# Seven-product groups: three and five over the pairs of down projections, and one in all ten later passes of gate and up

**Profiler page.** One profiled execution on the slowest core, in us unless ns is written; L12 is line 12 of the kernel. 1 busy time (PEld: TensorE's weight loads), 2 busy tenths in 40 slices (PEclk: granted clock), 3 DMA queues, 4 the chain that ended last, 5 costly groups with the idle time before them and its releaser, 6 DMA issues.

```text
span 1860.1 us, 22976 instructions
## 1 busy us (share of the span) xinstructions
PE 1841.0 (99%) x8466; PEld 1513.1 (81%) x8466; DVE 1457.8 (78%) x1652; ACT 1002.9 (54%) x1305; POOL 113.8 (6%) x162
## 2 busy tenths in 40 slices
PE   9999999999999999999999999999999999999998
PEld 7888888888877878888888888888888887787886
DVE  6888888865798788777896788888887479978765
ACT  6555555544555556555555645555554455555663
POOL 1000000000000001013551100000000000000010
PEclk9999999999999999999999999999999999999999
DMA  6866666666566665655556566766666666666654
GB/s 228 260 213 205 202 197 213 212 207 215 197 209 198 202 201 170 194 177 160 157 177 201 167 220 213 225 208 215 194 205 180 218 210 200 204 212 199 203 188 145
DMA packets 214153, 372.04 MB, mean 200 GB/s; under 512 B 16592, under 2 KB 41632, under 8 KB 213664
## 3 DMA queue, kind: packets, MB, share of 16 engines
q1 hardware_dynamic: 192560, 358.79, 61.2%
q10 hardware_dynamic: 21488, 11.86, 2.2%
HBM read 358.01 MB, written 2.10 MB: 194 GB/s over the span
## 4 chain that ended last, share of the span: by engine, by line
PE 89%; DVE 7%; DMA 3%; ACT 1%; issue 0%; POOL 0%; SPq 0%; DVEq 0%; POOLq 0%; ACTq 0%
PE bank L759 24%; PE bank L761 24%; PE bank L760 24%; PE bank L745 4%; PE bank L743 4%; PE bank L744 4%; DVE w_rest L1726 4%; DMA branch<-in_w_ffn_down 3%; PE bank L1132 1%; PE bank L865 1%; PE bank L1161 1%; DVE branch L1732 1%; PE bank L1143 1%; DVE branch L1735 0%; DVE branch L1734 0%; DVE w_rest L1713 0%
## 5 line engine op out<-in xcount | busy, mean ns | idle before, releaser
L759 PE MATMUL bank<-w_high,x_high 128*128 128x512 f32 (+1 forms) x1656 | 646.5, 390 | 1.0 <-DVE x_rest L2236 0.2
L761 PE MATMUL bank<-w_high,x_rest 128*128 128x512 f32 (+1 forms) x1656 | 641.5, 387 | 0.0
L760 PE MATMUL bank<-w_rest,x_high 128*128 128x512 f32 (+1 forms) x1656 | 641.0, 387 | 0.0
L1713 DVE TENSOR_TENSOR w_rest<-raw,w_high 128x1024 fp32r<-128x1024 f32 x230 | 282.8, 1237 | 141.0 <-ACT w_high L1275 139.7
L759 PEld LDWEIGHTS bank<-w_high,x_high 128*128 128x128 f32 x1656 | 311.1, 188 | 65.9 <-issue 2.6
L761 PEld LDWEIGHTS bank<-w_high,x_rest 128*128 128x128 f32 x1656 | 311.0, 188 | 64.0
L1408 ACT CAST w_high<-raw 128x1024 fp32r<-128x1024 f32 x224 | 235.8, 1053 | 234.5 <-PE bank L761 156.1
L1275 ACT CAST w_high<-raw 128x1024 fp32r<-128x1024 f32 x230 | 239.7, 1051 | 225.6 <-PE bank L761 192.6
L760 PEld LDWEIGHTS bank<-w_rest,x_high 128*128 128x128 f32 x1656 | 311.2, 188 | 61.6
L1897 DVE TENSOR_TENSOR w_rest<-raw,w_high 128x1024 fp32r<-128x1024 f32 x224 | 269.3, 1220 | 81.9 <-ACT w_high L1408 80.9
L1293 ACT CAST w_high<-raw 128x1024 fp32r<-128x1024 f32 x136 | 141.9, 1051 | 115.7 <-PE bank L761 102.9
(11 more groups left out here) (244 smaller groups left out, 2108.4 us busy)
## 6 DMA issues: line engine op xcount, KB each, us to landing
raw<-in_w_ffn_up SPq DMA_DIRECT2D x160, 512.0 KB, 4.7
raw<-in_w_ffn_gate SPq DMA_DIRECT2D x158, 512.0 KB, 4.5
raw<-in_w_ffn_down SPq DMA_DIRECT2D x144, 512.0 KB, 5.0
raw<-in_w_qkv SPq DMA_DIRECT2D x68, 512.0 KB, 3.9
raw<-in_w_o SPq DMA_DIRECT2D x32, 512.0 KB, 4.6
raw<-in_w_ple_gate SPq DMA_DIRECT2D x32, 512.0 KB, 4.6
branch<-in_w_ffn_down SPq DMA_DIRECT2D x30, 512.0 KB, 5.8
mix_chain<-in_w_ffn_gate SPq DMA_DIRECT2D x16, 512.0 KB, 5.1
```

The costliest lines, as they stand in the source:

```text
L759: nc.tensor.matmul(o[:, 0:width], xh, wh, start=first and c == 0, stop=False, skip_group_check=go_on)
L760: nc.tensor.matmul(o[:, 0:width], xh, wr, start=False, stop=False, skip_group_check=go_on)
L761: ins = nc.tensor.matmul(o[:, 0:width], xr, wh, start=False, stop=last and c == chunks - 1, skip_group_check=go_on)
L1713: nc.vector.tensor_tensor(to_rest, raw[:, k], to_high.bitcast(F32), ALU.subtract).then_inc(w_rest_done, 1)
```

**Old kernel.**

- Median of 3 runs: 1862.52 us (1861.68 to 1863.32)
- Profiled execution: own time, span: 1861.87 us, 1860.1 us
- TensorE (PE) busy: 1841.0 us, 99% of the span
- VectorE (DVE) busy: 1457.8 us, 78%
- ScalarE (ACT) busy: 1002.9 us, 54%
- DMA: 372.04 MB, mean 200 GB/s
- Granted TensorE clock, mean: 0.998
- Chain that ended last: PE 89%, DVE 7%, DMA 3%, ACT 1%

**Computes.**

```python
def swiglu(x, w_gate, w_up, w_down):
    return (jax.nn.silu(x @ w_gate) * (x @ w_up)) @ w_down
...
f = swiglu(rmsnorm(h, g_ffn1_pre[i]), w_ffn1_gate[i], w_ffn1_up[i], w_ffn1_down[i])
h = h + 0.5 * rmsnorm(f, g_ffn1_post[i])
...
f = swiglu(rmsnorm(h, g_ffn2_pre[i]), w_ffn2_gate[i], w_ffn2_up[i], w_ffn2_down[i])
```

**Modification.** The down projections' two pairs have three and five groups instead of four and four, each pair with its own order of slots. In the first pair a group has five whole slots among or behind its products; in the second pair the first group has four and the others three. A fifth set of activation mixes is formed in the second pair, into the place of the first set. Gate and up have a group in passes 1 to 10 instead of 1 to 8; the hardware loop over the last two passes is gone. One chain tile of gate and up now lies in another buffer, and its second chain tile is reloaded after the even accumulators of the pass before were corrected.

```diff
-    GROUPS = 4
+    GROUPS = [3, 5]
...
         own = [(kind, None, i) for kind in ("b11", "sum1", "b22", "sum3", "sum2", "b21", "sum4")]
-        return inner[0:1] + own[0:1] + inner[1:2] + own[1:3] + inner[2:3] + own[3:6] + inner[3:4] + own[6:]
-
-    MIX_FROM, MIX_TO = 1, FB - 2
+        if len(inner) == 3:
+            return inner[0:1] + own[0:1] + inner[1:2] + own[1:6] + inner[2:3] + own[6:]
+        return inner[0:1] + own[0:1] + inner[1:2] + own[1:3] + inner[2:3] + own[3:6] + inner[3:4] + own[6:] + inner[4:]
+
+    MIX_FROM, MIX_TO = 1, FB
...
-    G0 = 2 * GROUPS
-    PAIR_ORDER = (plains(0, G0, G0 + 5) + group(0, plains(0, G0 + 5, G0 + 9)) + group(1, plains(1, G0, G0 + 4))
-                  + group(2, plains(0, G0 + 9, G0 + 11) + plains(1, G0 + 4, G0 + 6))
-                  + group(3, plains(1, G0 + 6, G0 + 10)) + plains(0, G0 + 11, FS) + plains(1, G0 + 10, FS))
+    SPLIT = [2 * groups for groups in GROUPS]
+    E0, E1 = SPLIT
+    PAIR_ORDER = [
+        plains(0, E0, E0 + 4) + group(0, plains(0, E0 + 4, E0 + 9)) + group(1, plains(0, E0 + 9, E0 + 11) + plains(1, E0, E0 + 3))
+        + group(2, plains(1, E0 + 3, E0 + 8)) + plains(1, E0 + 8, FS - 4) + plains(0, E0 + 11, FS) + plains(1, FS - 4, FS),
+        plains(0, E1, E1 + 2) + group(0, plains(0, E1 + 2, E1 + 6)) + group(1, plains(0, E1 + 6, E1 + 8) + plains(1, E1, E1 + 1))
+        + group(2, plains(1, E1 + 1, E1 + 4)) + group(3, plains(0, E1 + 8, E1 + 9) + plains(1, E1 + 4, E1 + 6))
+        + group(4, plains(1, E1 + 6, E1 + 8) + plains(0, E1 + 9, E1 + 10)) + plains(0, E1 + 10, FS) + plains(1, E1 + 8, FS)]
...
-    COMBINE_AT = [0] + [at - 5 for at in GROUP_AT[1:]]
-    T_FIX, T_EVEN, T_ODD = GROUP_END[-1], GROUP_END[-1] + 3, PAIR_OPS - 1
+    COMBINE_AT = [{0: 0, GROUP_AT[0][1] - 5: 1, GROUP_AT[0][2] - 5: 2, GROUP_END[0][2] + 1: 3}, {GROUP_END[1][1]: 4}]
...
-        mix_chain = [sb("mix_chain0", [P, CPS, NB]), sb("mix_chain1", [P, CPS, NB])]
+        mix_chain = [gain_row, sb("mix_chain1", [P, CPS, NB])]
...
-                    if i > MIX_FROM:
-                        sp.wait_ge(w_rest_done, n0 + ffn_at(i - 1) + MIX_PLACE["sum3" if b else "sum4"] + 1)
+                    if i > MIX_FROM and b:
+                        sp.wait_ge(mix_even_fixed, f * (MIX_TO - MIX_FROM) + i - MIX_FROM)
+                    elif i > MIX_FROM:
+                        sp.wait_ge(w_rest_done, n0 + ffn_at(i - 1) + MIX_PLACE["sum4"] + 1)
...
-                n1 = n0 + len(FFN_OPS) - 2 * KS * MIX_TO
-                with pe.Fori(MIX_TO, FB) as i:
...
-                def combine(i):
+                def combine(j, i):
 
                     chunks = slice(CB * i, CB * i + CB)
+                    whole, mixed = (whole_late, mixed_late) if j else (whole_early, mixed_early)
                     dve.wait_ge(moved_rest, f * MOVED + i + 1)
+                    if j:
+                        dve.wait_ge(w_used, n0 + PAIR_AT[1] + GROUP_END[1][1] + 1)
...
-                        if j == 0 and t in COMBINE_AT:
-                            combine(COMBINE_AT.index(t))
-                        if j == 0 and t - 2 in COMBINE_AT:
-                            combine_rest(COMBINE_AT.index(t - 2))
+                        if t in COMBINE_AT[j]:
+                            combine(j, COMBINE_AT[j][t])
+                        if t - 2 in COMBINE_AT[j]:
+                            combine_rest(j, COMBINE_AT[j][t - 2])
```

More of the change, by code:

```diff
@@ L112, in layer_program @@
[L112 to L117, removed]
-    SUM_AT = {"sum1": 1, "sum3": 2, "sum2": 3, "sum4": 4}
-    def after_op(t):
-        return min(u for r, u in enumerate(RING_OPS) if r >= RING and RING_OPS[r - RING] >= t)
@@ L132, in layer_program @@
-    LAG = (PAIR_OPS - PAIR_RING) * (NBD // 2)
+    assert len(FFN_RING) % RING == 0 and 2 * len(FFN_OPS) % RING == 0
+    SPLIT = [2 * groups for groups in GROUPS]
[6 more added lines that the diff above has]
+        + group(4, plains(1, E1 + 6, E1 + 8) + plains(0, E1 + 9, E1 + 10)) + plains(0, E1 + 10, FS) + plains(1, E1 + 8, FS)]
@@ new lines, in layer_program @@
+    PAIRS_OF = range(NBD // 2)
+    PAIR_OPS = [len(order) for order in PAIR_ORDER]
+    PAIR_AT = [0, PAIR_OPS[0]]
+    DOWN_OPS = sum(PAIR_OPS)
+    RING_AT = [[sum(kind in RING_KINDS for kind, _, _ in PAIR_ORDER[j][:t]) for t in range(PAIR_OPS[j] + 1)] for j in PAIRS_OF]
+    RING_START = [0, RING_AT[0][-1]]
+    RING_OPS = [[t for t in range(PAIR_OPS[j]) if PAIR_ORDER[j][t][0] in RING_KINDS] for j in PAIRS_OF]
+    PLACE = [{item: t for t, item in enumerate(PAIR_ORDER[j])} for j in PAIRS_OF]
@@ new lines, in layer_program, with after_op @@
+    GROUP_AT = [[PLACE[j]["b11", None, i] for i in range(GROUPS[j])] for j in PAIRS_OF]
+    GROUP_END = [[PLACE[j]["sum4", None, i] for i in range(GROUPS[j])] for j in PAIRS_OF]
+    GROUPS_AT = [0, GROUPS[0]]
+    ALL_GROUPS = sum(GROUPS)
+    SUM_AT = {"sum1": 1, "sum3": 2, "sum2": 3, "sum4": 4}
+    def after_op(j, t):
+        return min(u for r, u in enumerate(RING_OPS[j]) if r >= RING and RING_OPS[j][r - RING] >= t)
+    CHAIN_AT = [[[RING_OPS[0][2 * RING - 1]] * 2], [[RING_OPS[1][RING - 1]] * 2]]
@@ new lines, in layer_program @@
+    for j in PAIRS_OF:
+        for i in range(1, GROUPS[j]):
+            CHAIN_AT[j].append([after_op(j, PLACE[j][end, None, i - 1]) for end in ("sum3", "sum4")])
+    FIRST_OF = [["row", 1, 0], [0, 1, 0, 1, 0]]
+    SECOND_OF = [[1, 0, 1], [1, 0, 1, 0, 1]]
+    COMBINE_AT = [{0: 0, GROUP_AT[0][1] - 5: 1, GROUP_AT[0][2] - 5: 2, GROUP_END[0][2] + 1: 3}, {GROUP_END[1][1]: 4}]
+    ODD_STOP = FS - 5
+    T_FIX = [max(PLACE[j]["plain", 1, ODD_STOP], PLACE[j]["sum2", None, GROUPS[j] - 1]) for j in PAIRS_OF]
@@ new lines, in layer_program @@
+    T_EVEN, T_ODD = [PLACE[j]["plain", 0, FS - 1] for j in PAIRS_OF], [PAIR_OPS[j] - 1 for j in PAIRS_OF]
+    EARLY_FREE = max(GROUP_END[1][-1], max(t for t, (kind, _, i) in enumerate(PAIR_ORDER[1]) if kind == "plain" and i < 16))
+    LAG = DOWN_OPS - RING_START[1] - RING_AT[1][-1]
+    assert DOWN_OPS % RING == 0 and LAG % RING == 0 and all(sorted(item[1:] for item in PAIR_ORDER[j] if item[0] == "plain") == [
+        (w, i) for w in range(2) for i in range(SPLIT[j], FS)] for j in PAIRS_OF)
@@ L172, in layer_program @@
     U_PLE = U_P + 1
[L173 removed]
+    T_TURN_P = PLACE[1]["plain", 1, FS - 4]
     UW = NB // BPB
@@ L283, in layer_program @@
         after_x = where[0]
-        where[0] = x_at
+        where[0] = x_at + CB * S * 4
         fix_late = sb("fix_late", [P, 2, 2, NB], line=LINE)
@@ L299, in chain @@
             return branch[:, b, j * CPS * NB:(j + 1) * CPS * NB].rearrange("p (c n) -> p c n", c=CPS)
-        whole = branch[:, 0, CPS * NB:2 * CPS * NB].rearrange("p (c s) -> p c s", c=CB)
-        mixed = branch[:, 1, CPS * NB:2 * CPS * NB].rearrange("p (m c n) -> p m c n", m=4, c=CPS)
+        whole_early = branch[:, 0, CPS * NB:2 * CPS * NB].rearrange("p (c s) -> p c s", c=CB)
+        mixed_early = branch[:, 1, CPS * NB:2 * CPS * NB].rearrange("p (m c n) -> p m c n", m=4, c=CPS)
         fix_early = branch[:, :, CPS * NB:2 * CPS * NB].rearrange("p t (a n) -> p t a n", a=2)
@@ L323, in layer_program @@
         assert turns_to <= nc.sbuf_usable_end
-        MIX_CHUNK = CB * MIX_TO - CB
-        where[0] = turns_from + MIX_CHUNK * 4 * S
+        where[0] = turns_from + FC * 4 * S
+        whole_late = sb("whole_late", [P, CB, S])
+        mixed_late = sb("mixed_late", [P, 4, CPS, P])
+        where[0] = turns_from + CB * (FB - 2) * 4 * S
         mix_high = sb("mix_high", [P, CB, S], F32R)
-        mix_chain = [sb("mix_chain0", [P, CPS, NB]), sb("mix_chain1", [P, CPS, NB])]
+        mix_parts = sb("mix_parts", [P, 4, CPS, P])
+        where[0] = turns_from + CB * (FB - 1) * 4 * S
+        mix_chain = [gain_row, sb("mix_chain1", [P, CPS, NB])]
         assert where[0] <= turns_from + FC * 4 * S
-        where[0] = turns_from + (FC + MIX_CHUNK) * 4 * S
+        where[0] = turns_from + (FC + CB * (FB - 2)) * 4 * S
         mix_rest = sb("mix_rest", [P, CB, S], F32R)
         mix_whole = sb("mix_whole", [P, CB, S])
-        mix_parts = sb("mix_parts", [P, 4, CPS, P])
         mix_first, mix_below = (mix_whole[:, a:a + CPS, :].rearrange("p c s -> p (c s)") for a in (0, CPS))
@@ L442, in slot @@
         def slot(n, k):
-            return (early_high[:, k], early_rest[:, k]) if early(n) else (w_high[:, k], w_rest[:, k])
+            if early(n):
+                return early_high[:, k], early_rest[:, k]
+            at = n % RING if isinstance(n, int) else k
+            return w_high[:, at], w_rest[:, at]
         pair_bank, o_bank, head_bank = bank[6], bank[7], bank[4:6]
@@ L479, in load_block @@
                     load(n + s, (k0 + s) % RING, v[:, chunks * s:chunks * s + chunks, bass.ds(col, width)])
[L481 to L492, removed]
             def ffn(n0, wg, wu, f, s0=0):
@@ L511, in ffn @@
                     kind, which, s, i = FFN_OPS[q]
[L512 to L515, removed]
```

(127 more changed lines are left out.)

77 lines of the change are left out of this document (25 added, 52 removed).

**Predicted.** The prediction took TensorE to bound the kernel where the change acts, with VectorE's recurrence stalling it in the second pair. Its terms, -5.4 - 5.4 + 17 = +6 us, gave 1868 us, range 1855 to 1877.

**Effect.** The edit cost 0.56% of the run time.

The kernel became slower. Over four runs each, the median went from 1862.82 us (1861.68 to 1863.32) to 1873.62 us (1872.24 to 1875.16): a ratio of 1.0056, 95% interval 1.0044 to 1.0068, or 10.8 us. The profiled execution took 1873.34 us.

The account below looks back on a forecast made before the run.

Parts of the forecast that it names:

- Four new groups in gate and up: Two more grouped passes in each feed-forward's gate and up: each group saves six matmuls, 1.36 us, about 5.4 us in all.
- The first pair gets rid of its stalls: Down projections, first pair: five whole slots between products remove most TensorE idling, about 2.7 us per feed-forward, 5.4 in all.
- The second pair, +17 us: Down projections, second pair: five groups with shorter TensorE work stall on VectorE's recurrence, 8.5 us lost per pair, 17 in all.
- VectorE's part of the cycle: Second pair: VectorE's recurrence from chain sum to chain sum, reload included, falls from 20.8 to 19.6 us, against TensorE's 17.6.
- the fifth mixes: Second pair: one sum and one remainder at 1.22 us each and four quarter-size operations add about 4 us to VectorE.
- The reload: Second pair: the DMA reloading the chain between the last remainder (sum4) and next chain sum, within the 19.6 us cycle.
- the four slots of lead: Second pair: the ring of four slots hides perhaps 1.5 of the 10 us from three cycles and the mixes.
- the other outcome: Faster if the reload lands some 2 us sooner or the ring's lead absorbs the shorter groups: about 1853 us; chance 0.27.
- The forecast's own gains: The two gains, in gate and up and in the down projections' first pair: -5.4 us each.

**Why the prediction was right in its mechanism and short in its size.**

The forecast was 1868 us, slower, in a range of 1855 to 1877; the measured time was 1873.62 us against 1862.82 before, 10.8 us more where about 6 were forecast. The main cause is the one it named. In the second pair of column blocks of each down projection, five groups with three whole slots in most of them give TensorE 17.6 us of work per group (78 matmuls at 0.226 us). VectorE's cycle beside it runs over the reload of a chain tile, one of the two tiles in which it forms the sums of weights, and that tile is free only when the group's last remainder (weights less their rounded part) is made. The cycle took 19.6 to 20.8 us, and 24.4 or 25.1 us where the fifth set of mixes falls into it. With a third chain tile, so that the reload starts earlier, and with the same work and the same bytes (only the loads of the gains moved as well), the kernel took 1852.51 us: 21.1 us less, of which 20.8 lie in the two second pairs by the traces.

Point by point:

- Four new groups in gate and up at 1.36 us each, -5.4 us. Right in kind and a little large: by milestones of the two traces (the VectorE products that close gate and up and each column block) the stages that hold them shrank by 2.9 and 1.7 us, 4.6 in all, and with the down projections put back to four and four groups the kernel took 1858.94 us, 4.0 us less than before. In the first feed-forward TensorE had no idle time in the two passes with new groups (82.00 of 82 us busy). In the second it waited once for VectorE there, 0.6 us, and that is where most of the difference lies.
- The first pair gets rid of its stalls, -5.4 us. The mechanism was right: TensorE's idle time of 1.1 and 1.8 us went to nothing. The pair shrank only by 1.6 and 2.3 us, 3.9 in all, because it has a group fewer, which is six matmuls, 1.36 us, more work for TensorE. The fifth group of the second pair gives these 1.36 us back; the forecast let the two cancel and booked neither. With them, the stalls were worth 3.0 and 3.7 us, 6.6 in all, near the idle time of the kernel before in these pairs (2.9 and 3.6 us).
- The second pair, +17 us. The mechanism was right and the size too small: it grew by 10.3 and 9.7 us, 20.0 in all, although its fifth group saves 1.36 us each time, so the stalls cost 11.7 and 11.1 us, 22.7 in all. VectorE's part of the cycle was forecast well (19.6 less the assumed 5.8 us of reload is 13.8; from the first sum at 620.05 to the end of the remainder at 633.99 it was 13.9), and so were the fifth mixes (2.84 us from 644.10 and a remainder of 1.14 us, 4.0 in all). The steps that failed in size are two. The reload was taken as 5.8 us from one row of before; from the end of the remainder to the first sum it took 6.6, 7.2 and 5.8 us in the first feed-forward and 6.9, 6.5 and 5.6 in the second, where three reloads of the kernel before took 5.6, 5.8 and 6.3. Three cycles therefore exceeded TensorE's work by 12.5 us (65.4 - 52.9) and by 11.8 us where 10 were forecast. And the four slots of lead were to hide 1.5 us of it; by these numbers they hid about 0.8 (an estimate). Why the reloads took longer than before is not shown by any run.
- The condition for the other outcome was that the reload comes sooner. That is just what the third tile did, and the forecast's time for that case was 1853 us; 1852.51 us was measured. The forecast's own gains would give 1862.5 - 10.8 = 1851.7 us there, so the closeness to 1853 is in part luck.

In sum, the milestones moved by -4.6 us in gate and up, -6.6 by the first pair's stalls and +22.7 by the second pair's, +11.5 together; the forecast had -5.4, -5.4 and +17. Its error is in the stalls of the second pair, 5.7 us too few.

Of the loss in the second pairs, forming the fifth set of mixes is the smaller part: without it the kernel took 1865.44 us, 8.2 us less, where the forecast had about 4 us in each feed-forward. With the reload out of the way the same mixes can cost little, since a cycle of VectorE then has room for most of them (20.1 us for the cycle that holds them, 18.3 and 17.6 for the others, against 17.6 of TensorE), and TensorE was idle for only 1.4 us from 620 to 690 us.

The Trainium skill, page "SBUF — State Buffer", section "The DMA setup-cost knee", fits a transfer as about 2 us and its bytes at 436 GB/s, with a note that the fit is an approximation and overstates the penalty at mid sizes; for 512 KB that would be an estimate of 3.2 us. The trace does not agree for this kernel: the 512 KB reloads of the down projection have a median of 5.7 us from issue to landing, among other transfers on the same engines.

The Trainium skill, page "Trainium Kernel Development and Optimization", section "Performance Expectations", calls the busy time of matmuls a bad metric for the distance from the roofline, because matmuls are pipelined. No run here measures that distance, but the traces show a weakness of the same kind: the same 8442 matmuls are 1840.1 us busy in the changed kernel and 1833.1 us with the third chain tile, so 7.0 of the 21.0 us between the two spans (1871.5 and 1850.5 us) lie inside the busy time.

**What to carry to other kernels.**

When a change takes work from the bound engine, look for the recurrence beside it that has not got shorter: here the cycle was operations on VectorE, then a reload into the tile just freed. Compare the two cycle times group by group, and not the busy shares: a VectorE busy 35.5 of 40 us beside a TensorE busy 34.5 of 40 was here the mark of two engines waiting in turn. One more buffer, taken from a tile that was idle in that stretch, took the reload's wait out of the cycle and turned a loss of 10.8 us into a gain of 10.5.

**What the runs showed of the hardware.**

A wait costs TensorE somewhat more than the idle time that the profile prints. In the timeline of the changed kernel the first matmul after a wait lasts 0.50 us instead of 0.39, and the next starts 0.34 us later instead of 0.23:

```profile
656.58 0.39 PE L752 MATMUL bank<-w_high,h_rest 128*128 128x512 f32 x1
657.36 0.50 PE L766 MATMUL bank<-w_high,h_high 128*128 128x512 f32 x1 [0.39 <-DVE w_rest L1716]
657.70 0.39 PE L767 MATMUL bank<-w_rest,h_high 128*128 128x512 f32 x1
```

From 656.58 to 657.36 is 0.78 us where 0.23 is usual: 0.55 us lost at a start, and 0.11 at the next, for a printed wait of 0.39 us. That is 0.27 us more than printed, and the waits printed as 0.60 us at 653.96 and 1.29 us at 1692.03 cost 0.27 us more than that too. These sums use the starts alone, since the ends of matmuls, the 0.50 us too, are modelled in the profile.

In the second pair of the second feed-forward's down projection a stall was followed by a lower clock. In windows of 2 us of the changed kernel (start:end, length, then busy us and count of TensorE, its weight loads, VectorE, ScalarE and GpSimd; the column before the last two is the granted clock):

```profile
1681.00:1683.00 2.00, 0.41 (x2) 0.00 (x0) 2.00 (x2) 0.79 (x1) 0.00 (x0) 1.00 0.10 38
1683.00:1685.00 2.00, 1.64 (x6) 1.32 (x7) 2.00 (x3) 1.20 (x2) 0.00 (x0) 0.80 0.18 49
1685.00:1687.00 2.00, 2.00 (x6) 1.62 (x5) 1.90 (x5) 0.00 (x0) 0.00 (x0) 0.50 0.64 213
1687.00:1689.00 2.00, 2.00 (x9) 1.54 (x9) 2.00 (x3) 0.00 (x0) 0.00 (x0) 0.85 0.00 0
```

TensorE was idle most of 1681 to 1683 us; then the granted clock fell to 0.50, which is 1.2 of 2.4 GHz, and 6 matmuls are counted in 2 us instead of 9 to 11. By these rows (0.20, 0.50 and 0.15 of 2 us) that dip cost about 1.7 us, an estimate. Not every such stall was followed by one: in the first feed-forward's second pair TensorE was idle from 666 to 668 us and the granted clock stayed at 1.00. In the run without the fifth set of mixes it was that pair which dipped, to 0.64 and 0.51 in the windows from 664 to 668 us, after 0.28 us busy in the two before. What decides this is not shown. Since the first feed-forward's second pair lost 10.3 us at a granted clock of 1.00, the dip is an addition to the loss and not its cause.
